# A two-layer hybrid diffusion step: layers written out, layer 1's first modulation ahead of the experts, a norm folded into the last scatter, an affine on two engines, and 16 KB runs of expert weights

**Profile.** How to read it: one execution, slowest core, us unless ns; L and a number is a source line. 1 busy time by engine, 2 the same in 40 slices (tenths; PEclk the granted TensorE clock), 3 DMA queues, 4 the chain that set the end, 5 groups by cost and what they waited for, 6 DMA issues and landing times.

```text
span 1961.7 us, 30102 instructions
## 1 busy us (share of the span) xinstructions
PE 1702.7 (87%) x11971; PEld 970.4 (49%) x11971; DVE 642.7 (33%) x1309; ACT 462.5 (24%) x1096; POOL 133.3 (7%) x152
## 2 busy tenths in 40 slices
PE   4898999999899779888579799999999995898884
PEld 3448865555555443323245597556555554332322
DVE  2475434322421232222326743524033114122224
ACT  2442441022500211111144324212142003111111
POOL 2004110100000000000200311110000000000000
PEclk8999999999999889999889999999999997999997
DMA  9424412323213439999842523231432043799980
GB/s 328 148 86 175 174 60 86 50 90 114 81 43 129 171 119 394 394 394 394 295 172 86 210 85 107 92 78 14 153 89 75 12 171 129 293 394 394 394 324 33
DMA packets 165644, 344.85 MB, mean 176 GB/s; under 512 B 21131, under 2 KB 23267, under 8 KB 165377
## 3 DMA queue, kind: packets, MB, share of 16 engines
q1 hardware_dynamic: 162560, 338.52, 48.1%
q0 software_dynamic: 2944, 4.39, 1.1%
HBM read 339.47 MB, written 3.41 MB: 175 GB/s over the span
## 4 chain that ended last, share of the span: by engine, by line
PE 71%; DMA 12%; DVE 6%; issue 4%; ACT 4%; DVEq 1%; PEld 1%; ACTq 0%; SPq 0%; PEldq 0%; POOL 0%; POOLq 0%
PE PS L737 22%; DMA arena<-in_w_expert_up_dram 11%; PE PS L1477 8%; PE PS L744 4%; PE PS L1377 4%; PE PS L1336 4%; PE PS L709 3%; PE PS L1265 3%; PE PS L1500 2%; PE PS L1202 2%; PE PS L919 2%; PE PS L927 1%; ACT hT L1561 1%; PE PS L931 1%; PE PS L785 1%
## 5 line engine op out<-in xcount | busy, mean ns | idle before, releaser
L737 PE MATMUL PS<-hT,ring 128*128 128x384 f32 x1344 | 449.8, 489 | 4.4 <-issue 2.3
L737 PEld LDWEIGHTS PS<-hT,ring 128*128 128x128 f32 x1344 | 251.9, 190 | 190.4 <-issue 18.9
L1477 PE MATMUL PS<-ring,arena 128*48 128x512 f32 x768 | 236.1, 613 | 37.5 <-DMA arena<-in_w_expert_up_dram 20.6
L1525 ACT ACTIVATE arena<-PS 128x512 f32<-128x512 f32 (+5 forms) x252 | 116.5, 497 | 519.8 <-PE PS L1500 147.1
L1477 PEld LDWEIGHTS PS<-ring,arena 128*48 128x48 f32 x768 | 68.7, 126 | 200.4 <-issue 167.3
L1477 PE MATMUL PS<-arena 128*48 128x512 f32 x256 | 119.6, 623 | 0.0
L2373 DVE TENSOR_TENSOR hT<-arena,PS 48x512 f32<-48x512 f32 x32 | 22.1, 690 | 248.9 <-ACT arena L1815 248.9
L1377 PE MATMUL PS<-arena,ring 128*128 128x384 f32 x256 | 85.0, 487 | 2.7 <-DVE arena L2278 2.7
L1336 PE MATMUL PS<-arena,ring 128*128 128x384 f32 x256 | 85.7, 487 | 1.5 <-ACT arena L1525 1.5
L744 PE MATMUL PS<-ring,hT 128*128 128x512 f32 x192 | 85.1, 597 | 0.7 <-issue 0.5
L1265 PE MATMUL PS<-hT,ring 128*128 128x384 f32 x256 | 85.5, 488 | 0.0
(11 more groups left out here) (332 smaller groups left out, 2113.2 us busy)
## 6 DMA issues: line engine op xcount, KB each, us to landing
ring<-in_w_expert_gate_dram SPq DMA_DIRECT2D x32, 2048.0 KB, 17.4
ring<-in_w_in_dram SPq DMA_DIRECT2D x26, 2048.0 KB, 9.5
ring<-in_ada_w_dram SPq DMA_DIRECT2D x24, 2048.0 KB, 16.6
ring<-in_w_expert_up_dram SPq DMA_DIRECT2D x16, 2048.0 KB, 22.0
ring<-in_w_expert_down_dram SPq DMA_DIRECT2D x16, 2048.0 KB, 19.2
arena<-in_w_expert_up_dram SPq DMA_DIRECT2D x16, 2048.0 KB, 21.9
arena<-in_w_expert_down_dram SPq DMA_DIRECT2D x16, 2048.0 KB, 19.0
ring<-in_w_out_dram SPq DMA_DIRECT2D x4, 2048.0 KB, 8.3
```

What stands on the lines that cost most here:

```text
L737: ins = mm(out, w[:, k, 128 * c:128 * c + 128], hT[:, k, :], start=k == 0, stop=k == KT - 1)
L1477: ins = mm(PS[64 * n:64 * n + ROWS, u % 2, :], xsT[:, k, u, :], expert_view(3 * u + n)[:, k, :], start=k == 0, stop=k == KT - 1)
L1525: return f(out, in_, ACT.Copy)
```

**Timings so far.**

| | us |
|---|---|
| median of 3 runs | 1965.46 (1964.28 to 1965.94) |
| the profiled execution | 1963.25 |
| its span, first to last instruction | 1961.7 |
| PE busy | 1702.7 (87%) |
| DVE busy | 642.7 (33%) |
| ACT busy | 462.5 (24%) |
| POOL busy | 133.3 (7%) |

**Task.**

```python
def _layer(x, cvec, lw, ctx):
    mod = jax.nn.silu(cvec) @ lw["ada_w"] + lw["ada_b"]
    sh1, sc1, g1, sh2, sc2, g2 = [m[:, None, :] for m in jnp.split(mod, ADA_CHUNKS, axis=-1)]
    h = _rms_norm(x, lw["norm1_g"]) * (1.0 + sc1) + sh1
    mix, new_ctx = _token_mix(h, lw, ctx)
    x = x + g1 * mix
    h = _rms_norm(x, lw["norm2_g"]) * (1.0 + sc2) + sh2
    x = x + g2 * _expert_choice_ffn(h, lw["w_router"], lw["w_expert_gate"],
                                    lw["w_expert_up"], lw["w_expert_down"])
    return x, new_ctx

def _expert_choice_ffn(h, w_router, w_gate, w_up, w_down):
    ...
    aff = jax.nn.softmax((h @ w_router).astype(jnp.float32), axis=-1)
    gates, idx = lax.top_k(aff.transpose(0, 2, 1), cap)
    ...
    xs = h[bidx, idx]
    hid = (jax.nn.silu(jnp.einsum("becd,edf->becf", xs, w_gate))
           * jnp.einsum("becd,edf->becf", xs, w_up))
    ye = jnp.einsum("becf,efd->becd", hid, w_down) * gates[..., None].astype(h.dtype)
    return jnp.zeros_like(h).at[bidx, idx].add(ye)
```

**Patch.**

- The layer loops, and SP's inner loop over expert slots, are written out; waits are on constants.
- SP issues the first four ada blocks of layer 1 behind layer 0's `w_out`, ahead of its experts. PE does them, and the transpose of the vectors, between the last sum of squares and the router's sums of layer 0 (`ada_first`); the turn stands in expert 0.
- POOL loads layer 1's vectors behind layer 0's attention. The router's weights have a semaphore of their own.
- Layer 1's first squares are made and summed block by block beside the last `combine` steps.
- The scaled x comes in quarters; ACT does the affine of blocks 0 to 4, DVE of 5 to 7; the first convolution group waits for h block by block, and the gate sums stand behind it. The router's sums wait block by block.
- The start: conditions and the head of the constant table first, x on its own semaphore, four ada blocks, then the rest of the table. x is transposed and copied in four pieces.
- Expert weights: row p*8 + k (gate, up) or p*4 + k (down) goes to partition p, so that a partition reads one run of 16 KB. The contraction's channels are regrouped alike: the gather takes every eighth column of `h_tok`, the transposes of `hid` every fourth.

```diff
+def block_order():
+    order = [(0, i) for i in range(RING)]
+    for l in range(DEPTH):
+        order += [(l, i) for i in range(RING, PLAIN_BLOCKS)]
+        if l + 1 < DEPTH:
+            order += [(l + 1, i) for i in range(RING)]
+        order += [(l, i) for i in range(PLAIN_BLOCKS, LAYER_BLOCKS)]
+    return order
...
-            sp.dma_start(const[:, :], consts).then_inc(start_in, 16)
-            sp.dma_start(x_tok[:, 0:1, :], x_prompt.rearrange("b (t p) d -> p (b t) d", p=128)).then_inc(start_in, 16)
...
+            sp.dma_start(const[:, 0:head], consts[:, 0:head]).then_inc(start_in, 16)
+            sp.dma_start(x_tok[:, 0:1, :], x_prompt.rearrange("b (t p) d -> p (b t) d", p=128)).then_inc(x_in, 16)
+            sp.dma_start(x_tok[:, 1:3, :], x_sample.rearrange("b (t p) d -> p (b t) d", p=128)).then_inc(x_in, 16)
+            for b in range(4):
+                load_block(0, b, rows(ada_w, 0, 512 * b, 512 * b + 512))
+            sp.dma_start(const[:, head:], consts[:, head:]).then_inc(const_in, 16)
...
-                    src = w[ds(l, 1), ds(e, 1)].rearrange("a e (k p) n -> p (a e k) n", p=128)
+                    src = w[ds(l, 1), ds(e, 1)].rearrange("a e (p k) n -> p (a e k) n", p=128)
...
+                if l + 1 < DEPTH:
+                    for b in range(4):
+                        load_block(l + 1, b, rows(ada_w, l + 1, 512 * b, 512 * b + 512))
+                for n in range(3 * NE):
+                    slot_free(l, PLAIN_BLOCKS + n)
...
+                if l + 1 < DEPTH:
+                    pool.wait_ge(done["at_dve"], at("at_dve", l, ("pn", 2, 1)))
+                    load_vectors(l + 1)
+                    pool.wait_ge(done["rt_pe"], at("rt_pe", l, "part"))
+                    load_router(l + 1)
...
+            def ada_first(l):
+
+                pe.wait_ge(vec_in, (l + 1) * (16 * VEC_LOADS))
+                tr(PS[:, 2, 0:125], vec_row[0:125, :], 125).then_inc(T["ada_pe"].mark("vec"), 1)
+                for b in range(4):
+                    ada_block(l, b, 0, 1, b)
...
+                    channels(blk, j % 4, PS[:, j % 4, 0:N], None if j else normed(l, 0)).then_inc(T["conv_pe"].mark(("p", j)), 1)
...
                     if j == 0:
+                        partial_sums(w_small, 4).then_inc(T["gate_pe"].mark("part"), 1)
...
+                square_sum(l, 1, KT - 1)
+                if l + 1 < DEPTH:
+                    ada_first(l + 1)
+                pe.wait_ge(router_in, 16 * (l + 1))
+                partial_sums(w_rt, 7, normed(l, 1)).then_inc(T["rt_pe"].mark("part"), 1)
...
-                        mm(PS[:, 2 + k % 4, 0:256], h_tok[:, t, 128 * k:128 * k + 128],
+                        mm(PS[:, 2 + k % 4, 0:256], h_tok[:, t, k:D:KT],
...
+                    if u == 0 and l + 1 < DEPTH:
+                        ada_turn(l + 1, 0, 7)
...
-                        ins = tr(PS[:, 2 + u % 2, ROWS * f:ROWS * f + ROWS], hid[0:ROWS, u % 2, 128 * f:128 * f + 128], ROWS)
+                        ins = tr(PS[:, 2 + u % 2, ROWS * f:ROWS * f + ROWS], hid[0:ROWS, u % 2, f:512:4], ROWS)
...
                 for k in range(KT):
                     combine(NE // PACK - 1, k)
+                    if l + 1 < DEPTH and k >= 2:
+                        square_sum(l + 1, 0, k - 2)
...
+                for q in range(4):
+                    ks = slice(2 * q, 2 * q + 2)
+                    TT(hT[:, ks, :], xT[:, ks, :], over(rstd[:, :], 1, 2), ALU.mult)\
+                        .then_inc(T["nrm_dve"].mark(("xn", which, q)), 1)
...
+                for k in OWN:
+                    for g, a0, a1 in GROUPS:
+                        n = 2 * (KT * which + k) + g
+                        ins = TS(hT[:, k, a0:a1], hT[:, k, a0:a1], affine[:, n:n + 1], mod[:, sh + k, g:g + 1], ALU.mult, ALU.add)
```

**Outcome.** Change in run time: -4.7%.

The changed kernel takes 1871.55 us (median of 4 runs, 1870.11 to 1872.70), the kernel before 1964.93 (4 runs): a ratio of 0.9529, with a 95% interval from 0.9516 to 0.9542. The profiled execution took 1871.02, its span 1869.2.

The account below looks back on a forecast made before the run. PE, busy 87%, waits at the start, second norms and routers, layer boundary and transfer-bound experts. -5.8 - 8.2 - 34.4 - 29.4 + 1 = -76.8 gives 1886.5 profiled, 1889 as median; range 1862 to 1925.

Parts of the forecast that it names:

- Start: Up to the second convolution channel: constant table behind the ada blocks, channel at 57.9 instead of 63.73, -5.8 (bounds -4, -9).
- Routers: Second norm and router: sums end earlier through quarters, split affine and block-wise waits; -3.2 in layer 0, -5.0 in layer 1.
- Boundary: Between the layers: vector-load wait, ada blocks and affine wait go; second convolution channel at 984.9 instead of 1019.28, -34.4.
- the price of the square sums: At the boundary: PE's interleaved square sums push the last update's end from 966.16 to 968.6, counted within the boundary's -34.4.
- Experts: Expert weight loads: 16 KB runs at 421 GB/s, 4.98 a load instead of 5.33, -14.7 a layer, -29.4 in all.
- The first rival: Experts: PE binds them, with loads at 434 GB/s or more; 18.6 less than forecast, 1870; chance 0.20.
- Who binds them: Experts: PE's own pace 14.3 an expert against 14.9 for three loads, so transfers still bind.
- Strided loads: PE's stationary operands in the experts: +1 taken, 6.7 a layer if double, +37 if four times; slow-load rival 1925, chance 0.10.
- Loops: Layer loops on all engines written out: about 840 register instructions a layer go, no wait ends; 0, bound -7.
- Its signs: Profile after: channel 1 near 57.9 and 19 us after x's last update, loads 421 GB/s, up-weight wait halved, hid transposes 0.42.

Follow-up runs that it names:

- the first experiment: The changed kernel with expert weights read in runs of 2 and 4 KB again and contiguous stationary operands, all else as changed: 1907.11 us, ratio 0.9722.

**Why the prediction was right, and where it was off.**

Of the 16 us by which the span gained more than forecast, 9.3 lie in the experts, 2.1 in the start and 1.7 in the boundary. Two stages that were taken as 0, the mixers of layer 1 and the final norm, gave 2.1 and 1.9. The first shows with the loops written out alone; why either gains, no run settled. The routers, up to the first expert, took back 1.5.

- **Start**, forecast 5.8, came 7.9. The weight block landed within 1 us of the forecast. The size that was off is the gate sums: 2.79 was their duration at the lower clock, behind idle time; behind the convolution they take 1.50. The convolution's first group took 7.26, where 6.7 were counted.
- **Routers**, 3.2 and 5.0: measured 2.7 and 5.2 to the end of the sums, as worked out. From there to the first expert it takes 0.9 and 0.3 longer than before. Strided gathers explain it in part: with contiguous ones (the first experiment) that stage takes 28.4 and 28.0, in the changed kernel 29.2 and 28.7.
- **Boundary**, 34.4: 36.1 by the table, 33.9 with the price of the square sums. The order of its parts came as told, by the experiments. Its size was right in part by luck, by two errors that nearly cancel: the affine on two engines was counted, but PE at its lower clock is the slower of the two, so the first group ended 15.6 behind the last update and not 13.0; and the gate sums behind it took 1.50 and not 2.79.
- **Experts**, 29.4 less 1: 37.7 by the table, 39.9 with the price of the square sums put at the boundary. This is the term that was mis-sized, by two numbers. The rate was taken as 421 GB/s, a mean of three rows of one microsecond that run from 386 to 460; the loads made 428. So each of the 41 loads that lie between the first expert and the last expert's up weights gained 0.43 instead of 0.35, 18 a layer. And the last expert's matmuls no longer start from an idle PE: 8.82 became 7.09 in both layers, which the forecast had given to the rival alone.
- **Who binds them.** The forecast set PE's 14.3 an expert against 14.9 for three loads, and let the transfers win. The 14.3 is a mean over the first five experts, which hold most of the later gathers; over all, without loads PE took 209.08 / 15 = 13.9. On the other side the first two experts of every 16 are prefetched. So 41 loads of 4.90 behind a first release at about 7 end near 208 plus their landing, an estimate. Both come to about 210. The first rival had the time right and the condition wrong. It asked for 434 GB/s, which does not follow from its own rows: three loads in 14.3 us are 3 x 2.097 MB / 14.3 = 440 GB/s.
- **Strided loads.** They are slower, by half in the transposes and by three quarters in the later gathers, so less than double. On the path they cost about nothing, because the transfers end as late. The Trainium skill ("Advanced Engine Details and Errata", SBUF Cachelines) says that a pattern with a different line at each access pays. The trace agrees and adds the size, 0.65 against 0.42. The Trainium skill ("DMA: Bandwidth & Descriptors", Specifications) gives 512 B as the least transfer for line rate. Read as the length of a run, it does not hold here: 2 and 4 KB ran at 394 GB/s, 4 KB at 409, 16 KB at 428.
- **Loops**, taken as 0 with a bound of 7: 4 to 10 when made alone.
- **Its signs.** The first convolution came out earlier than said (55.8 against 57.9, and 17.1 behind the last update against 19). Two signs were wrong: transposes of hid took 0.65 and not 0.42, and PE's wait for up weights, said to be halved and not gone, fell from 37.5 to 4.7. The first belongs to a price that was put at nearly nothing, the second to the experts' term.

**What to carry to other kernels.**

Where a stretch is bound by transfers, count the runs, not only the bytes: here the three rates fit 9.6 ns of a DMA engine for each run, and reading weights so that a partition takes one run gave 38 us, 2%. Its price, the strided operands, was hidden by the transfers. Compare the limits of a stage as totals over the stage, prefetch and lead included, and not as paces of one step; then remove both limits together, or neither removal shows. A treatment that pays at one norm is worth trying at every norm: the same edit at the end of the kernel gave another 13 us.

**What the runs showed of the hardware.**

The number of runs also bears on how long SP is held by the issue of a load while others are under way. From the timelines, with short runs (the first experiment) and with long ones (the changed kernel):

```profile
814.13 7.66 SPq L603 DMA_DIRECT2D arena<-in_w_expert_up_dram  x1
```

```profile
809.50 0.43 SPq L603 DMA_DIRECT2D arena<-in_w_expert_up_dram  x1
```

It is 7.66 us for a load of 1024 runs behind other loads, 0.43 for one of 128. The runs alone do not do it: in the same experiment a load of 1024 runs that was issued at 709.47, after 9 us in which the transfers moved 2 GB/s, took 0.37. The transfers were busy all the time around the long issue (share 1.04), so that it shows no cost there. Where a queue carries loads that others need soon, it could be a second cost of short runs, which no run here measured.
